# A scheduled eight-core backbone step: squares of a norm's last block apart, the last backward slot in another order, the output weight ahead of the root

**Profile.** How to read it: one execution, slowest core, us unless ns; L and a number is a source line. 1 busy time by engine, 2 the same in 40 slices (tenths; PEclk the granted TensorE clock), 3 DMA queues, 4 the chain that set the end, 5 groups by cost and what they waited for, 6 DMA issues and landing times.

```text
span 3994.7 us, 51587 instructions; the slowest of 8 cores (3984.4 to 3994.7 us)
## 1 busy us (share of the span) xinstructions
PE 3791.4 (95%) x17952; PEld 1704.8 (43%) x17952; DVE 1897.5 (47%) x3154; ACT 1831.7 (46%) x2666; POOL 205.2 (5%) x372
## 2 busy tenths in 40 slices
PE   5997889999999999999999999999999999999988
PEld 2443333444444444444444444444444444444433
DVE  3434774464575566444655333444334444333432
ACT  4205771464565566444565315444353444525321
POOL 0000000000000000000000000000000000000000
PEclk8998899999999999999999999999999999999999
DMA  9988376676666656666555464555646455463533
GB/s 301 266 248 200 75 167 194 203 237 207 201 206 231 201 198 231 220 197 186 143 179 195 157 211 142 179 200 175 210 150 212 160 179 205 151 230 140 176 140 114
DMA packets 117672, 760.85 MB, mean 190 GB/s; under 512 B 14725, under 2 KB 14885, under 8 KB 54314
## 3 DMA queue, kind: packets, MB, share of 16 engines
q1 hardware_dynamic: 85546, 588.43, 44.1%
q0 software_dynamic: 31872, 169.12, 15.5%
HBM read 663.88 MB, written 139.49 MB: 201 GB/s over the span
## 4 chain that ended last, share of the span: by engine, by line
PE 89%; ACT 3%; DVE 3%; issue 2%; DMA 2%; POOL 0%; DVEq 0%; SPq 0%; ACTq 0%; POOLq 0%
PE PS L435 88%; DMA STG<-w_mod 1%; DMA CWX<-w_wx 1%; ACT L451 1%; PE PS L975 1%; PE PS L971 1%; DMA FHF<-HFS 0%; DVE SQT L468 0%; ACT FBB L451 0%; ACT CBB L451 0%; ACT XM L451 0%; ACT FTH L451 0%; ACT SQ L451 0%; DVE TMP L468 0%; DVE H L456 0%
## 5 line engine op out<-in xcount | busy, mean ns | idle before, releaser
L435 PE MATMUL PS<-XM,WR 128*128 128x512 bf16 x6592 | 1490.3, 382 | 33.0 <-ACT XM L451 19.0
L435 PEld LDWEIGHTS PS<-XM,WR 128*128 128x128 bf16 x6592 | 647.5, 98 | 822.8 <-issue 58.1
L435 PE MATMUL PS<-H,WR 128*128 128x512 bf16 x3520 | 767.9, 380 | 17.3 <-DVE H L456 11.2
L451 ACT ACTIVATE TMP<-PS 128x512 f32<-128x512 f32 x680 | 395.5, 596 | 791.6 <-PE PS L435 788.3
L435 PE MATMUL PS<-HM,WR 128*128 128x512 bf16 x2752 | 633.7, 383 | 18.9 <-ACT HM L451 11.6
L456 DVE TENSOR_TENSOR H<-TMP,PS 128x512 bf16<-128x512 f32 x440 | 299.6, 685 | 694.8 <-PE PS L435 681.7
L435 PEld LDWEIGHTS PS<-H,WR 128*128 128x128 bf16 x3520 | 344.2, 98 | 437.0 <-issue 26.2
L451 ACT ACTIVATE SQ<-XG 128x2048 bf16<-128x2048 f32 x78 | 148.5, 1909 | 654.2 <-DVE XG L468 613.1
L435 PE MATMUL PS<-YG,WR 128*128 128x512 bf16 x1856 | 424.3, 380 | 13.1 <-DVE YG L456 9.8
L468 DVE SCALAR_TENSOR_TENSOR XG<-PS,GH,XG 128x512 f32<-128x512 f32 x240 | 178.5, 748 | 534.6 <-PE PS L435 530.8
L435 PEld LDWEIGHTS PS<-HM,WR 128*128 128x128 bf16 x2752 | 269.3, 99 | 345.3 <-issue 34.0
(11 more groups left out here) (170 smaller groups left out, 2796.8 us busy)
## 6 DMA issues: line engine op xcount, KB each, us to landing
WR<-s_gu SPq DMA_DIRECT2D x176, 1024.0 KB, 5.6
WR<-s_wd SPq DMA_DIRECT2D x128, 704.0 KB, 4.5
WR<-s_f SPq DMA_DIRECT2D x64, 1024.0 KB, 6.2
STQ<-w_gu SPq DMA_DIRECT2D x22, 1024.0 KB, 11.2
XG<-xin SPq DMA_DIRECT2D x10, 2048.0 KB, 13.6
XG<-XA SPq DMA_DIRECT2D x10, 2048.0 KB, 11.9
yout<-XG POOLq DMA_DIRECT2D x9, 2048.0 KB, 10.7
WR<-s_wg SPq DMA_DIRECT2D x16, 1024.0 KB, 6.4
```

The source lines that it names most:

```text
L435: ins = e.matmul(o, lhsT=l, rhs=rh, start=(start and i == 0), stop=(stop and i == n - 1))
L451: return e.activation(out=out, in_=res(in_), func=func, **kw)
```

**Old kernel.**

- time, median of 3: 3994.23 us (3992.75 to 4008.96)
- time of the profiled execution: 3996.28 us
- its span on the slowest core: 3994.7 us (others 3984.4 to 3991.3)
- PE busy: 3791.4 us, 95%
- DVE, ACT, POOL busy: 1897.5, 1831.7, 205.2 us
- PE in the chain that ended last: 89%
- granted TensorE clock, cores' means: 0.976 to 0.982

**Task.**

```python
def rms_norm(x, g):
    xf = x.astype(jnp.float32)
    y = xf * lax.rsqrt(jnp.mean(xf * xf, axis=-1, keepdims=True) + EPS)
    return (y * g.astype(jnp.float32)).astype(x.dtype)

def trunk_layer(x, cond, h0_f, h0_b, p):
    ...
    x = x + 0.5 * g1 * swiglu(modulate(x, p['norm1'], sh1, sc1), p['ff1_gate'], p['ff1_up'], p['ff1_down'])
    y, hf, hb = mixer(modulate(x, p['norm2'], sh2, sc2), h0_f, h0_b, p)
    x = x + g2 * y
    x = x + 0.5 * g3 * swiglu(modulate(x, p['norm3'], sh3, sc3), p['ff2_gate'], p['ff2_up'], p['ff2_down'])
    return x, hf, hb
```

**Change tried.** Squares of a norm are now taken as blocks 0 to 3, 4 to 6 and 7, and the sum matmuls as seven and one. In the final norm of tile 0 the output weight is multiplied in by ScalarE, in place, in operations placed ahead of the products with the root; those products are plain ones, two of eight on GpSimd. At A = 1 five of the eight down projections of the feed-forward come behind the output projection of tile 0, the half result of the merge lies in `MB`, over scan buffers, and the side work has other times. The scheduler's model takes 320 in place of 270 KB a us for transfers and 2.0 in place of 2.6 for a converting load.

```diff
--- before.py
+++ after.py
@@ -17,7 +17,7 @@
 NT = 10
 EPS = 1e-6
 GR = 32
-DMABW = 270000.0
+DMABW = 320000.0
 SWITCH_BIAS = 6.0
 PE_LAT = 0.15
 
@@ -485,7 +485,7 @@
 
         def ld(eng, out, in_, r=(), cast=False):
             P.add(eng, lambda e: e.dma_start(out=out, in_=in_), list(r), ks(out), dma=True, dur=ISSUE[eng],
-                  cost=dcost(out, 2.6 if cast else 1.0))
+                  cost=dcost(out, 2.0 if cast else 1.0))
 
         def st(eng, out, in_, w=()):
             P.add(eng, lambda e: e.dma_start(out=out, in_=in_), ks(in_), list(w), dma=True, dur=ISSUE[eng], cost=dcost(in_, 1.0))
@@ -534,6 +534,7 @@
         PC.r["WX"].append(al("CWX3", [128, 1024], BF16, at=hoff[0] + 18464))
         PC.r["XCB"].append(al("CXCB1", [128, 528], BF16, at=hoff[0] + 20512))
         PC.r["XCB"] += [al("CXCB%d" % (2 + i), [128, 528], BF16, at=x1 + 1056 * i) for i in range(2)]
+        MB = al("MB", [128, 8, 512], F32, at=o)
         G9 = al("G9", [128, 8, 512], BF16, at=x0)
         XGT = al("XGT", [128, 8, 512], F32, at=soff)
         RS = [al("RS%d" % i, [128, 512], F32) for i in range(2)]
@@ -647,11 +648,13 @@
                     ts("dve", GH[:, c_, k, :], MOD[:, c_, 8 * i:8 * i + 8], 0.5, None, ALU.mult)
 
         def norm_sq(xg, hh):
-            act(SQ[:, 4 * hh:4 * hh + 4, :], xg[:, 4 * hh:4 * hh + 4, :], AF.Square)
+            for lo, hi in ((0, 4),) if hh == 0 else ((4, 7), (7, 8)):
+                act(SQ[:, lo:hi, :], xg[:, lo:hi, :], AF.Square)
 
         def norm_mm():
             b = nb()
-            mm(bank(b), [(ONES[:], SQ[:, m, :]) for m in range(8)], [SQ[:], ONES[:]])
+            mm(bank(b), [(ONES[:], SQ[:, m, :]) for m in range(7)], [SQ[:, 0:7, :], ONES[:]], stop=False)
+            mm(bank(b), [(ONES[:], SQ[:, 7, :])], [SQ[:, 7, :], ONES[:]], start=False)
             return b
 
         rcnt = [0]
@@ -894,8 +897,14 @@
 
         def final_sides(t, xg, rs, tq0, tq1, tm, ta, da):
             def yf(m):
+                if t == 0:
+                    tt("pool" if m % 3 == 2 else "dve", xg[:, m, :], xg[:, m, :], rs[:], ALU.mult)
+                    return
                 stt(xg[:, m, :], xg[:, m, :], VT[:, R_NF + m:R_NF + m + 1], rs[:], ALU.mult, ALU.mult)
             r = [(tq0, lambda: norm_sq(xg, 0)), (tq1, lambda: norm_sq(xg, 1)), (tm, lambda: norm_rs(norm_mm(), rs))]
+            if t == 0:
+                for m in range(8):
+                    r.append((tq0 + 0.1 if m < 4 else tm + 0.1 * m, lambda m=m: act(xg[:, m, :], xg[:, m, :], AF.Copy, scale=VT[:, R_NF + m:R_NF + m + 1])))
             for m in range(8):
                 r.append((ta + da * m, lambda m=m: yf(m)))
             for q in range(4 if t == 0 else 1):
@@ -1359,20 +1368,28 @@
 
         for A in range(7, -1, -1):
             xg = Ts[A]["xg"]
-            main = ff_gu(2, [(XM, H[0])], False) + ff_d(2, [(A, xg, H[0])], False)
-            sides = final_sides(A, xg, RS[0], 100, 114, 118, 121, 2.4)
+            main = ff_gu(2, [(XM, H[0])], False)
+            fd = ff_d(2, [(A, xg, H[0])], False)
+            late = 5 if A == 1 else 0
+            main += fd[:8 - late]
+            base = 100 if A != 1 else 190
+            sides = final_sides(A, xg, RS[0], base, base + 14, base + 18, base + 21, 2.4)
             if A >= 1:
                 B = A - 1
                 T = Ts[B]
-                main += f_steps(1, [T], False) + f_steps(2, [T], False) + out_steps([T], False)
+                if A == 1:
+                    T["m2"] = MB
+                main += f_steps(1, [T], False) + f_steps(2, [T], False) + out_steps([T], False) + fd[8 - late:]
+                e0 = 77 if A > 1 else 57
                 for c in range(8):
-                    t0 = 6 + 8.3 * c
+                    t0 = 6 + 8.3 * c if A > 1 else 2 + 6.2 * c
                     sides += [(t0 - 10, lambda B=B, c=c: b_ldxc(B, c)), (t0, lambda B=B, c=c: b_gate(B, c)),
                               (t0 + 7.5, lambda B=B, c=c: ix(J[(B, c, 1)])),
-                              (74 + 4.5 * c, lambda B=B, c=c: b_ldhf(B, c)),
-                              (77 + 4.5 * c, lambda B=B, c=c: b_e1(B, c)), (82.5 + 4.5 * c, lambda B=B, c=c: b_scan(B, c))]
+                              (e0 - 3 + 4.5 * c, lambda B=B, c=c: b_ldhf(B, c)),
+                              (e0 + 4.5 * c, lambda B=B, c=c: b_e1(B, c)), (e0 + 5.5 + 4.5 * c, lambda B=B, c=c: b_scan(B, c))]
                 sides.append((40, lambda B=B, T=T: ld_xa(B, T["xg"])))
-                sides += norm_sides(B, 2, T["xg"], RS[1], XM, 178, 186, 190, 193, 2.2)
+                nq = 178 if A > 1 else 156
+                sides += norm_sides(B, 2, T["xg"], RS[1], XM, nq, nq + 8, nq + 12, nq + 15, 2.2)
                 if A >= 2:
                     C = A - 2
                     sides.append((170.5, lambda C=C: ld_hm(C)))
```

**Outcome.** Faster: a run takes 1.2% less time than it did.

The changed kernel takes 3945.9, 3946.9 and 3947.6 us, against 3993.5 us before: the ratio is 0.9875, 95% interval 0.9844 to 0.9906. In some executions of every kernel here the cores of one die run at a lower clock and end some per cent later (4164 and 4199 us for the changed kernel); such cores are left out of every time and ratio here, and of the profiled execution of the kernel with the constants alone that leaves cores 4 to 7. The profiled execution took 3947.58 us; the spans of its cores run from 3928.9 to 3946.0 us, where they ran from 3984.4 to 3994.7.

What follows compares the result with a forecast made beforehand. The prediction took TensorE to bound the kernel. From 3994.2 us it took 16 for the last slot and 4 for the tail, added 2 for side effects: 3976, then 3974 with a better order; range 3957 to 3992.

Steps and rivals of the forecast that it cites:

- the last slot: Last backward slot: five of eight down projections of block 1 cover TensorE's 15.3 us at the norm; gain about 16 us.
- side effects: Scan work comes 20 us earlier, under gate and up projections; more table loads and waits for SiLU take back some 2 us.
- the tail: TensorE's end to the span's end: shorter last squares and matmuls, two of eight products leave VectorE; together about 4 us.
- the new order: Faster transfer model reorders everything, above all the first 700 us; 0 on average, plus or minus 12 us.
- for a better order: Whole schedule: a little extra gain from better ordering, taking the sum from 3976 to 3974 us.
- the third term of the sum: Reordering by the faster transfer model, mainly the first 700 us with 126 us of TensorE standstill; 0, plus or minus 12.
- the standstill also costs clock: Behind the last slot's standstill, 528 matmuls took 221 ns each against 216, some 2.6 us more, granted clock 0.84.

**Why the prediction was right about the late part and wrong about the time.**

The forecast was 3974 us with a range of 3957 to 3992: 16 us off for the last slot less 2 for side effects, 4 for the tail, and 0 for the new order, with 2 more "for a better order" at the end. The kernel takes 3947. The direction and the last slot were right; the step that failed is the third term of the sum, which gave the new constants of the scheduler's transfer model "0 on average, plus or minus 12". Ahead of the last slots the changed kernel is 31 us earlier than the kernel before, and 28 of these come with one part of that term alone.

**Main cause of the outcome: the order of VectorE's casts in the first 230 us.** The kernel brings the f32 weights of this stage through four staging buffers, and VectorE casts them. With 270 KB a us the model had each load land late and so put its cast behind other VectorE work; on the chip the load had landed (on core 5 VectorE waited 0.6 us for staged loads, and TensorE 14.6 us for late casts), the buffer stayed taken, and the transfers ran at 264 to 272 GB/s. With 320 the casts stand about where their loads land: VectorE waits 45.6 us for them on that core (16.1 to 45.6 on the eight), the transfers run at 296 to 319 GB/s, the last staged cast starts 35 us earlier, and TensorE reaches its 1500th weight load (of 17952, counted as its progress) 33 us earlier. The proof is the kernel before with the faster figure for those staged loads and nothing else: 3967.7 us, with 32 us gained by load 2500 and 28 at load 17000 and at the end. The whole change without the two constants took 3979.6 us and had none of the early gain. Nor is it a lucky draw of one order: four kernels with the faster figure, alone or with other edits, were 30 to 35 us earlier at load 1500, and the three without it 1 to 5 us later. Other figures than 320 were not tried.

**Why it was not seen.** The first 700 us were looked at and their 126 us of standstill were noted, but the waits were called spread and the term set to zero, since a new order can fall either way. Two things in the profile pointed one way. The transfers of the first 300 us stood at 271 GB/s, by the model's own figure (270) a full load, though their engines were busy for a share of 0.89 and the first slice of the page has 301 GB/s; the model's figure was therefore below what the chip had shown. And no line had VectorE waiting for the loads that it casts, which is the mark of casts that stand too late. Neither gives a size; both give a sign.

**What was gained early was partly lost and found again.** With the constants alone, 22 of the 26 us at load 5500 are lost by load 7500 (waits for VectorE's gate products of 29.7 us in place of 8.0), and some 15 are gained by load 10000; there 19 us are left. With the split of the norm in it as well, the forward pass comes out better: such waits are 5.8 us in the changed kernel, and 8 us are lost there. A kernel with the constants and the split and nothing else loses 8.6 us there, so that the split brings it, some 13 us, though only together with the constants: by itself it showed no gain beyond the spread (ratio 0.9988, 0.9949 to 1.0027). In the time of that kernel (3981.6 us) the gain did not show, since six of its cores ran at a lower clock from 475 to 635 us. At load 17000 the whole change stands at 31 us and the staged loads alone at 28, so for all of the new order outside the staged casts the forecast's 0 was nearly right. That is luck: the constants alone stand at 17 there, 11 us behind the staged loads alone, and the split brings some 13 back. Why the products came to stand late, operation by operation, and what brings the 15 us by load 10000, was not traced.

**The last slot: right.** Forecast 16 us less up to 2 for table loads and waits; measured 16 us between the weight loads 17000 and 17500 in the changed kernel, and 16 us off the time with that part alone (3977.8 us). The five down projections covered the norm but for 2.26 us of standstill. The idea that the standstill also costs clock was right: in the 50 us with and behind it the eight cores had a granted clock of 0.84 to 0.95, and in the changed kernel, from 3800 to 3850 us, seven have 1.00 and one 0.97.

**The tail: mis-sized, 4 us forecast, 1 measured.** From the last eviction to the end of the span it was 16.9 us (3977.84 to 3994.7) and is 15.8 (3930.18 to 3946.0). The squares and sums gave what they should, 2.6 us of the nearly 3 in the forecast: from the eviction to the first product it is 5.1 us, where it was 7.7. What stands behind took it back. The timeline of the changed kernel:

```profile
3931.03 0.63 ACT L451 ACTIVATE SQ<-XG 128x512 bf16<-128x512 f32 x1 [1.22 <-DVE XG L468]
3931.75 0.72 ACT L451 ACTIVATE XG<-XG,VT 128x512 f32<-128x512 f32 x1
...
3932.48 1.28 ACT L451 ACT_TABLE_LOAD   x1
...
3935.28 5.83 DVE L456 TENSOR_TENSOR XG<-XG,RS 128x512 f32<-128x512 f32 x6 [4.35 <-ACT RS L451]
3935.33 3.43 POOL L456 TENSOR_TENSOR XG<-XG,RS 128x512 f32<-128x512 f32 x2 [85.34 <-ACT RS L451]
```

Six products on VectorE take 5.83 us (1.04 us each; neighbours overlap a little), while GpSimd does two; before, eight with the weight in them took 5.39 us (0.74 each). So the share that was to shorten this part made it 0.4 us longer. From the end of VectorE's last product to the end of the span, in which the last store lands, it is 4.9 us where it was 3.8; why was not traced. Together that is 10.7 us where it was 9.2. The kernel before with the split of squares and sums alone took 14.3 us from the last eviction to the end, so the output weight ahead of the root, with its sharing, cost about 1.5 us.

**What to carry to other kernels.**

When a schedule is made from a model, a constant of the model is an edit to the order of everything: compare it with what the profile shows of the chip (here 270 assumed where windows reach 320 GB/s), and look whether the engine that consumes a staged load ever waits for it. If it never does while transfers are below their best, its work stands too late and holds the buffers; a bit of waiting there is the better sign. Try such a constant first for the one kind of load that it was read from: here it gave 28 us for the staged loads alone and nothing was lost later, while for all transfers 22 us were lost again in another stage.

**What the runs showed that was not expected.**

- A plain f32 product of 128x512 took 1.04 us on VectorE with GpSimd at the same work (1.73 us each there), while the product with a scalar in it took 0.74 us alone. The Trainium skill, page "GPSIMD Engine Reference", section "Performance versus the Vector engine", has a `tensor_tensor` add of 2048 f32 elements take 1.96 times as long on GpSimd as on VectorE; the ratio here, against 0.74, is 2.3. It gives no figure for both at once, and no run here had the plain product on VectorE alone, so that sharing is the likely cause, not a shown one.
- The same order of instructions can get different clocks on different cores of one execution: 0.79 on core 4 and 0.91 on core 6 from 475 to 515 us, and their spans ended 19 us apart (3963.9 and 3944.6). Spans of single cores, and progress by weight loads, told more there than the slowest core's time.
